# A gated linear-recurrence mixer: where exponent products, head norms and the first output unit are issued

**Trace summary.** One profiled execution on the slowest core, in us unless ns is written; L12 is line 12 of the kernel. 1 busy time (PEld: TensorE's weight loads), 2 busy tenths in 40 slices (PEclk: granted clock), 3 DMA queues, 4 the chain that ended last, 5 costly groups with the idle time before them and its releaser, 6 DMA issues.

```text
span 2814.1 us, 35829 instructions
## 1 busy us (share of the span) xinstructions
PE 2723.7 (97%) x14090; PEld 2230.1 (79%) x14090; DVE 1186.9 (42%) x1915; ACT 936.8 (33%) x1305; POOL 921.2 (33%) x221
## 2 busy tenths in 40 slices
PE   8998999999999999999999999999998999999997
PEld 7887788888788877888877778888876777888886
DVE  6556444253522225101259733614433563361542
ACT  3353422222533334222244524212234543421222
POOL 2220244443332223344432123444432112344441
PEclk9999999999999999999999999999999999999999
DMA  7520334443222212233221012222221111222221
GB/s 302 187 113 37 127 134 164 180 164 120 86 68 70 80 46 75 93 101 103 76 89 69 31 53 102 93 97 97 93 80 49 42 46 54 103 90 100 94 96 54
DMA packets 44173, 271.43 MB, mean 96 GB/s; under 512 B 5087, under 2 KB 8695, under 8 KB 15896
## 3 DMA queue, kind: packets, MB, share of 16 engines
q1 hardware_dynamic: 40032, 266.23, 26.9%
q10 hardware_dynamic: 4024, 3.54, 0.6%
HBM read 267.62 MB, written 2.13 MB: 96 GB/s over the span
## 4 chain that ended last, share of the span: by engine, by line
PE 68%; issue 23%; POOL 4%; DVE 3%; ACT 1%; POOLq 0%; DVEq 0%; ACTq 0%
PE lin L709 19%; PE lin L710 19%; PE lin L711 19%; POOL wlo L674 4%; PE bank L1216 2%; PE lin L1196 2%; PE bank L843 1%; PE bank L1208 1%; PE bank L868 1%; PE bank L1495 0%; PE bank L1372 0%; PE lin L851 0%; DVE tmp L2900 0%; PE bank L1352 0%; PE bank L1183 0%
## 5 line engine op out<-in xcount | busy, mean ns | idle before, releaser
L674 POOL TENSOR_TENSOR wlo<-raw,whi 128x2048 fp32r<-128x2048 f32 (+3 forms) x213 | 920.8, 4323 | 1854.2 <-ACT whi L1667 1854.2
L709 PE MATMUL lin<-hhi,whi 128*128 128x512 f32 x1976 | 782.6, 396 | 11.5 <-DVE hlo L2416 2.6
L711 PE MATMUL lin<-hhi,wlo 128*128 128x512 f32 x1976 | 770.5, 390 | 0.0
L710 PE MATMUL lin<-hlo,whi 128*128 128x512 f32 x1976 | 770.2, 390 | 0.0
L1667 ACT ACTIVATE whi<-raw 128x2048 fp32r<-128x2048 f32 (+3 forms) x213 | 384.2, 1804 | 963.9 <-PE lin L711 900.8
L709 PEld LDWEIGHTS lin<-hhi,whi 128*128 128x128 f32 x1976 | 371.5, 188 | 101.2 <-issue 10.2
L709 PE MATMUL lin<-ghi,whi 128*128 128x512 f32 x1120 | 441.1, 394 | 3.0 <-DVE sq L2856 1.2
L710 PE MATMUL lin<-glo,whi 128*128 128x512 f32 x1120 | 437.0, 390 | 0.0
L711 PE MATMUL lin<-ghi,wlo 128*128 128x512 f32 x1120 | 436.6, 390 | 0.0
L711 PEld LDWEIGHTS lin<-hhi,wlo 128*128 128x128 f32 x1976 | 371.3, 188 | 78.8
L710 PEld LDWEIGHTS lin<-hlo,whi 128*128 128x128 f32 x1976 | 371.7, 188 | 74.8 <-issue 1.2
(11 more groups left out here) (450 smaller groups left out, 2843.6 us busy)
## 6 DMA issues: line engine op xcount, KB each, us to landing
raw<-in_w SPq DMA_DIRECT2D x171, 1024.0 KB, 4.9
adw_a<-in_ada SPq DMA_DIRECT2D x30, 1024.0 KB, 4.9
adw_b<-in_ada SPq DMA_DIRECT2D x18, 1024.0 KB, 6.4
raw<-in_w SPq DMA_DIRECT2D x20, 768.0 KB, 4.4
raw<-in_w SPq DMA_DIRECT2D x16, 640.0 KB, 3.9
raw<-in_w SPq DMA_DIRECT2D x6, 512.0 KB, 3.5
x<-in_x SPq DMA_DIRECT2D x1, 2048.0 KB, 17.0
out<-x SPq DMA_DIRECT2D x8, 256.0 KB, 2.0
```

What stands on the lines that cost most here:

```text
L674: nc.gpsimd.tensor_tensor(wlo[:, slot, 0:size], raw[:, slot, 0:size], whi[:, slot, 0:size].bitcast(F32), ALU.subtract).then_inc(s.wlo_ok, 1)
L709: pe.matmul(dst, lh, rh, start=first, stop=False)
L710: pe.matmul(dst, lh, rl, start=False, stop=False)
L711: return pe.matmul(dst, ll, rh, start=False, stop=last)
```

**Old kernel.**

| what | value |
|---|---|
| time, median of 3 (lowest, highest) | 2809.45 us (2808.03, 2814.86) |
| span of the profiled execution | 2814.1 us |
| profiled execution | its span, above; device times are listed for the three runs alone |
| busy: PE, DVE, ACT, POOL | 97%, 42%, 33%, 33% |
| chain that ended last, by engine | PE 68%, issue 23%, POOL 4%, DVE 3%, ACT 1% |
| window 180 to 360 us: PE busy, granted clock | 162.26 us of 180.00, 0.98 |
| window 192 to 213 us: PE, DVE, ACT busy | 18.68, 15.17, 8.43 us of 21.00 |

**Computes.**

```python
def hgrn2_mixer(q_raw, f_raw, v_raw, g_raw, lb, out_gain):
    q = silu(q_raw)
    log_f = logaddexp(log(lb), log1p(-lb) + log_sigmoid(f_raw))
    k = (1.0 - lb) * sigmoid(-f_raw)
    def step(state, inp):                      # over chunks of the sequence
        o_inter = einsum('bhtk,bhkv->bhtv', qt * exp(bt), state)      # bt = cumsum(log_f)
        a = causal(einsum(qt, exp(bt_t - bt_s), kt))
        o_intra = einsum('bhts,bhsv->bhtv', a, vt)
        state = exp(b_last) * state + einsum('bhsk,bhsv->bhkv', kt * exp(b_last - bt), vt)
        return state, o_inter + o_intra
    o = rms_norm(o, out_gain) * silu(g_raw)    # norm over the 128 values of a head, per token
    return o

y = concatenate([pool_mixer(...), hgrn2_mixer(...)]) @ hyb_w_out      # 1024 x 1024
x = x + gate * rms_norm(y, g_post)
```

**Modification.** The third group of a head's exponent pairs is issued in that head, and the first two groups of the next head are issued one pair at a time between the levels. The norms of heads 0 to 2 are no longer taken in the head behind each: their sums of squares are gathered as single columns in one bank, one square root and one reciprocal serve all three, and the rest is done in the last head, with the high part now copied by ScalarE. The first unit of the output projection is issued chunk by chunk (`out_part`) in the last head and behind it. Semaphore and tile names are added for it. A split of a weight unit moves from ahead of the last value tile to behind the first four exponentials, and three small operations on VectorE move to the end of the mixer.

```diff
...
 
-                def exponents(h, g):
-
-                    if g == 0:
+                def exponent(h, g, t):
+
+                    if h == HGRN_H:
+                        return
+                    if g == t == 0:
                         pe.wait_ge(s.lfh_ok, h + 1)
                         pe.wait_ge(s.lfl_ok, h + 1)
-                    w = wx[:, 384 * g:384 * g + 384]
-                    for t in range(TT):
-                        i = 12 * h + 4 * g + t
-                        if i >= 2:
-                            pe.wait_ge(s.e_ok, i - 1)
-                        bank = LB[i % 2]
-                        pe.matmul(bank[:, 0:384], lfh[:, h, t, :], w, start=True, stop=False)
-                        pe.matmul(bank[:, 0:384], lfl[:, h, t, :], w, start=False, stop=True).then_inc(s.e_mm, 1)
+                    w, i = wx[:, 384 * g:384 * g + 384], 12 * h + 4 * g + t
+                    if i >= 2:
+                        pe.wait_ge(s.e_ok, i - 1)
+                    bank = LB[i % 2]
+                    pe.matmul(bank[:, 0:384], lfh[:, h, t, :], w, start=True, stop=False)
+                    pe.matmul(bank[:, 0:384], lfl[:, h, t, :], w, start=False, stop=True).then_inc(s.e_mm, 1)
+
+                def out_part(c, after=None):
+
+                    if c == 0:
+                        pe.wait_ge(s.wlo_ok, n.up(s.wlo_ok))
+                        pe.wait_ge(s.e_ok, 12 * HGRN_H)
+                        bank_free()
+                        bank_free()
+                    pe.wait_ge(s.y_ok, c + 1)
+                    for t in range(2):
+                        at = c * 256 + t * P
+                        mm = three(LB[(st.tile + t) % 4][:, :], whi[:, st.u % 2, at:at + P], wlo[:, st.u % 2, at:at + P],
+                                   *hidden(c), c == 0, c == DC - 1)
+                        if c == DC - 1:
+                            mm.then_inc(s.mm, 1)
 
...
                     pe.wait_ge(s.osq_ok, h + 1)
-                    if h:
-                        pe.wait_ge(s.rb_rd, h)
-                    column_sums(LB[3], sq[:, 0, :], True, True).then_inc(s.os_mm, 1)
+                    if h == HGRN_H - 1:
+                        pe.wait_ge(s.y_ok, 5)
+                    for t in range(TT):
+                        mm = pe.matmul(LB[3][:, 4 * h + t:4 * h + t + 1], sq[:, 0, t * P:(t + 1) * P], ones[:, 0:1],
+                                       start=True, stop=True)
+                    mm.then_inc(s.os_mm, 1)
 
                 def norm_rows(h):
 
-                    pe.wait_ge(s.r4_ok, h + 1)
-                    spread(LB[3], r4).then_inc(s.rb_mm, 1)
+                    if h == 0:
+                        pe.wait_ge(s.r4_ok, 1)
+                    elif h == 1:
+                        pe.wait_ge(s.og_ok, HGRN_H - 1)
+                    elif h == 2:
+                        pe.wait_ge(s.st_ok, HGRN_H)
+                    else:
+                        pe.wait_ge(s.r4_ok, 2)
+                        pe.wait_ge(s.y_ok, 6)
+                    spread((LB[3], B6, B7, B6)[h], r16[:, 4 * h:4 * h + 4]).then_inc(s.rb_mm, 1)
 
                 pe.wait_ge(s.ev_a, n.at(s.ev_a) + 4)
                 pe.wait_ge(s.wx_ok, 1)
-                for g in range(3):
-                    exponents(0, g)
+                for g in range(2):
+                    for t in range(TT):
+                        exponent(0, g, t)
                 for h in range(HGRN_H):
-                    ob, hv = (B6, LB[2])[h % 2], slice(h * P, (h + 1) * P)
+                    ob, hv, last = (B6, LB[2])[h % 2], slice(h * P, (h + 1) * P), h == HGRN_H - 1
                     level(h, 0)
+                    exponent(h, 2, 0)
                     pe.wait_ge(s.kd_ok, h + 1)
...
                     mm.then_inc(s.kt_mm, 1)
+                    exponent(h, 2, 1)
                     level(h, 1)
+                    exponent(h, 2, 2)
                     pe.wait_ge(s.kt_ok, h + 1)
                     for t in range(TT - 1):
                         mm = pe.matmul(B7[:, t * P:(t + 1) * P], zkt[:, t, :], zv[:, t, hv], start=True, stop=True)
                     mm.then_inc(s.st_mm, 1)
+                    exponent(h, 2, 3)
                     level(h, 2)
+                    exponent(h + 1, 0, 0)
                     if h:
                         norm_columns(h - 1)
-                    if h < HGRN_H - 1:
-                        exponents(h + 1, 0)
+                    exponent(h + 1, 0, 1)
+                    if last:
+                        out_part(0)
                     level(h, 3)
-                    if h:
-                        norm_rows(h - 1)
+                    exponent(h + 1, 0, 2)
+                    if last:
+                        norm_rows(0)
+                    exponent(h + 1, 0, 3)
                     pe.wait_ge(s.st_ok, h + 1)
...
                     mm.then_inc(s.oz_mm, 1)
-                    level(h, 4)
-                    if h < HGRN_H - 1:
-                        exponents(h + 1, 1)
-                    for l in range(5, 8):
+                    for l in range(4, 8):
                         level(h, l)
+                        exponent(h + 1, 1, l - 4)
+                        if last and l < 6:
+                            norm_rows(l - 3)
+                        if last and l < 7:
+                            out_part(l - 3)
                     pe.wait_ge(s.a_rd, 8 * h + 8)
                     for t in range(TT):
                         tk = slice(t * P, (t + 1) * P)
                         mm = pe.matmul(ob[:, tk], zv[:, t, hv], za[h % 2][:, tk], start=False, stop=(t == TT - 1))
                     mm.then_inc(s.o_mm, 1)
-                    if h < HGRN_H - 1:
-                        exponents(h + 1, 2)
+                out_part(4)
                 norm_columns(HGRN_H - 1)
+                out_part(5)
                 norm_rows(HGRN_H - 1)
-                switch(s.ev_a)
+                out_part(6)
+                out_part(7)
+                st.u, st.tile = st.u + 1, st.tile + 2
+                n.up(s.y_ok, DC)
                 pe.wait_ge(s.og_ok, HGRN_H)
-                pe.wait_ge(s.rb_rd, HGRN_H)
-                lin(4, hidden, s.y_ok, sums_after)
+                for t in range(2):
+                    sums_after(t)
+                lin(3, hidden, None, lambda t: sums_after(t + 2))
                 root_rows(2)
...
                     act.activation(zk[:, h, :], zk[:, h, :], ACT.Exp).then_inc(s.zk_ok, 1)
-                tokens(zv, 1)
-
-                def exponents(h, g):
-
-                    for t in range(TT):
+                for t in range(TT):
+                    act.wait_ge(s.mm, n.up(s.mm))
+                    act.activation(zv[:, t, 256:512], LB[(tile[0] + t) % 4][:, 0:256], ACT.Copy).then_inc(s.ev_a, 1)
+                    n.up(s.ev_a)
+                tile[0] += TT
+
+                def exponents(h, g, ts=range(TT)):
+
+                    for t in ts:
                         i = 12 * h + 4 * g + t
...
 
-                def root_columns(h):
-
-                    act.wait_ge(s.os_mm, h + 1)
-                    act.activation(r4, sums_of(LB[3]), ACT.Sqrt, bias=eps_rms, scale=1.0 / P).then_inc(s.rt_ok, 1)
-
-                for g in range(3):
-                    exponents(0, g)
+                def root_columns(first, end):
+
+                    act.wait_ge(s.os_mm, end)
+                    act.activation(r16[:, 4 * first:4 * end], LB[3][:, 4 * first:4 * end], ACT.Sqrt, bias=eps_rms, scale=1.0 / P)\
+                        .then_inc(s.rt_ok, 1)
+
+                def normed_high(h):
+
+                    act.wait_ge(s.on_ok, h + 1)
+                    act.activation(hidden(4 + h)[0], (LB[3], B6, B7, B6)[h][:, :], ACT.Copy).then_inc(s.oh_ok, 1)
+
+                exponents(0, 0)
+                split_next()
+                exponents(0, 1)
                 for h in range(HGRN_H):
+                    exponents(h, 2, (0,))
                     act.wait_ge(s.kt_mm, h + 1)
                     act.activation(zkt[:, :, :], B7[:, :].rearrange("p (t k) -> p t k", t=TT), ACT.Copy).then_inc(s.kt_ok, 1)
-                    if h:
-                        root_columns(h - 1)
+                    exponents(h, 2, (1, 2, 3))
                     if h < HGRN_H - 1:
                         exponents(h + 1, 0)
                         exponents(h + 1, 1)
+                    else:
+                        load_root()
+                        root_columns(0, HGRN_H - 1)
+                        for k in range(HGRN_H - 1):
+                            normed_high(k)
                     act.wait_ge(s.o_mm, h + 1)
                     act.activation(sq[:, 0, :], (B6, LB[2])[h % 2][:, :], ACT.Square).then_inc(s.osq_ok, 1)
-                    if h < HGRN_H - 1:
-                        exponents(h + 1, 2)
-                root_columns(HGRN_H - 1)
+                root_columns(HGRN_H - 1, HGRN_H)
+                normed_high(HGRN_H - 1)
                 out_tiles(4, 2)
...
```

(51 more changed lines are left out.)

**Effect.** The edit hardly moved the run time (-0.19%).

The changed kernel takes 2806.49 us (median of 9 runs, 2803.49 to 2810.1), the kernel before 2812.25 us in the same runs: a ratio of 0.9981, with an interval of 0.9973 to 0.999. It was measured again later: 2804.82 us against 2811.19 us, ratio 0.9978 (0.9969 to 0.9988). So the change saves about 0.2%, some 6 us, where 10 us was forecast and more than 0.3% was thought the likeliest.

The account below looks back on a forecast made before the run. TensorE was taken to wait on partners in the recurrence; 8 us from heads 1 and 2, 4 us from start and head 0 and the early first unit, less a 5 us stall, gave 10 us saved: 2799.5 us, range 2793 to 2806.

Parts of the forecast that it names:

- the stall: Behind the third output tile, TensorE waits some 5 us for ScalarE's square, held up by the late load of unit 12.
- Heads 1 and 2: In the recurrence, each of these heads gets 4.0 us shorter, 8 us together, from heads starting 20.8 us apart.
- The waits for exponentials: TensorE's waits for ScalarE's exponentials, 5.1 us in all; each of heads 1 and 2 loses about 2.0 us of them.
- the 0.7 us ahead of level 7: A TensorE wait in each of heads 1 and 2 that an exponent pair now fills, 0.7 us a head.
- the norm rows' 0.9 us: Norm rows move out of each of heads 1 and 2, saving 0.9 us a head.
- The 0.4 us for the column sums: Column sums in each of heads 1 and 2 save 0.4 us a head.
- Start and head 0: 4 us saved: the 1.9 us value-tile wait and four pairs go, against the moved weight split and GpSimd's low part.
- Eighth chunk: Last input chunk of the output projection, counted at about 267 instead of 273.7 us, with the last head starting at 239.
- from the eighth chunk to the end of the second unit: In the output projection, 18 us including a wait of some 5 us; the second unit ends near 285 instead of 295.3 us.
- its way to slower: Single pairs cost more than they hide, GpSimd slows VectorE, the stall drops the clock: 2819 us; chance 0.05 of over 0.3% slower.
- The rest of the program is unchanged: Outside the recurrence and the first two output units nothing changes, so the 10 us saved there is the whole saving.

**Why the prediction was wrong in its size.**

Here the stretch is the time from the last value tile ahead of the recurrence to the end of the output projection, by traces; the kernel before took 139.97 us for it, the changed kernel 131.58 us in its first trace and 132.68 us in its second.

The main cause of the measured outcome: the change makes the recurrence and the first output unit 17 us shorter (8.4 us kept, 6.0 and 2.6 us lost again), and a weight load that is issued only once the last of the projection's eight input chunks is counted gives half of it back, through a 6.0 us wait of TensorE and 2.6 us of half clock behind it. ScalarE has to split the loaded weights before it takes the square that TensorE waits for. With the loads of the third and fourth output unit moved ahead of that count, and nothing else, the changed kernel took 2795.68 us, 0.9936 of the kernel before (0.992 to 0.9953), where it takes 0.9981 (0.9973 to 0.999) without. The same move in the kernel before did nothing (ratio 0.9999, 0.9989 to 1.0009).

The forecast was 10 us saved, with the stall named at some 5 us; measured were about 6 us by the medians and 8.4 and 7.3 us by the stretch in two traces. The direction and the chain of the stall (late load, split, square, TensorE) were right; the time put on it was too small. Point by point:

- **Heads 1 and 2, 4.0 us each forecast: 4.9 us each.** They are 15.9 us apart instead of 20.8. The waits for exponentials, 2.0 us a head, and the 0.7 us ahead of level 7 went, and the norm rows' 0.9 us moved, as forecast. The 0.4 us for the column sums did not come: with one column each instead of 128 they took 0.81 us against 0.82. In their place came two terms that were not in the sum: the wait ahead of a head's last product fell from 0.8 to 0.5 us, and a level followed by an exponent pair takes 0.81 us where levels in a row take 0.89. Part of the old waits were ScalarE's two table loads a head for the square root, 1.28 us each, of which the changed kernel has one in all, in its last head. The Trainium skill, ScalarE: Activation LUTs, section "What ACT_TABLE_LOAD costs", puts such a load at about 1283 ns and adds a drain; the trace, with 1.28 us, agrees on the load.
- **Start and head 0, 4 us forecast: 4.7 us in one trace, 3.1 us in the other.** Head 1 begins 23.5 us behind the last value tile instead of 28.1, and 25.1 us in the second trace (204.89 - 179.81). The kernel before had 3.4 us of half clock in this part (184.7 to 188.1 us), the second trace of the changed kernel too (190.6 to 194.0 us), the first had none: so that the first trace came out above 4 us and not below it was luck of the clock. GpSimd's low part did block VectorE: one operand product took 5.04 us, and TensorE waited 1.98 us. With the split of the weight unit put back to its old place that product took 0.69 us and head 1 began 0.9 us sooner, in one run. The Trainium skill, SBUF — State Buffer, section "SBUF: two separate sides", says that VectorE, with two inputs in SBUF, and a GpSimd operation that reads SBUF share one port pair as a lock: the one that starts first has it for its whole instruction, and the other is blocked. The trace agrees: the product ends at 190.72 us, 0.55 us behind the low part (190.17 us).
- **Eighth chunk 6.7 us sooner forecast: 8.6 us** against the last value tile (83.5 instead of 92.2 us), and 7.1 us in the second trace (85.1 us). The four parts of the output unit and the norms in the last head made the last head 28.3 us long from its start to the eighth chunk, with 28 forecast; the surplus is that of the heads before it, 1.8 us of it from heads 1 and 2. The kernel before lost up to 1.7 us each in two pieces of half clock ahead of its eighth chunk (184.7 to 188.1 and 263.2 to 266.6 us), which no term of the forecast held.
- **The step that failed: from the eighth chunk to the end of the second unit, 18 us forecast, 22.05 us measured** (263.91 to 285.96 us). Two terms were too small. The raw data of the third output unit was taken to land 9.8 us behind the eighth chunk, as the same load did in the kernel before; it was there after 11.1 us. With it the wait, "some 5 us", became 6.0 us. And behind the wait the sum put nothing on the clock, although the forecast named it in its way to slower: granted 0.50 up to 282.7 us, 2.6 us. Together these are 3.9 of the 4.05 us. The load's latency behind the chunk was sized from a run in which it was hidden; the clock's price was left out without a reason. With matmuls that nobody reads in the wait, the clock stayed at 1.00 and the work behind it took 6.1 instead of 8.5 us.
- **"The rest of the program is unchanged"** holds for the instructions but not for the clock. Each trace has several pieces of half clock of 3.4 us or more, some at about the same place in every trace, some not; the kernel before has them as well. The first trace's 8.4 us lies just above the interval of the medians (2.8 to 7.6 us), the second trace's 7.3 us inside that of its own runs (3.4 to 8.7 us). The granted clock recorded for each run says where most of the rest went. Its mean is 0.9907 in the changed kernel, in both sets (9 and 10 runs), against 0.9919 and 0.9924 in the kernel before (13 and 19 runs) and 0.9928 with the early load. An estimate from these: 0.0012 to 0.0017 of 2810 us, 3 to 5 us of clock time more than before, of which the 6.8 us at half clock at the wait are 3.4. The profiled run of the kernel before stood at 0.991, and the two pieces of half clock in its stretch, 3.4 us of clock time, offset in the traces what the changed kernel loses at the wait. Its span of 2814.1 us is long for that kernel, which is why the two spans lie 10.6 us apart and the medians 5.8. Which pieces a typical run has, and where, was not traced, so the last 1 to 2 us stay open.
- **The range, 2793 to 2806 us, missed by 0.5 us.** It hung on the earlier median of the kernel before, 2809.45 us of three runs, which is 2812.25 us over nine. A base 2.8 us higher would have moved the range over the measured time, so the range was missed by the base as much as by the saving.

Was the early first unit worth doing? Not as it stands. With the unit issued behind the last head and the load left late the kernel took 2801.5 us, ratio 0.9956 (0.994 to 0.9973), and its stretch was 2.6 and 3.7 us shorter than the two of the changed kernel. Only beside the early load does the early unit pay: 4.4 us by the traces, 5.8 us by the medians.

**What to carry to other kernels.**

When work is pulled forward, look for each load whose issue is tied to an event that the work used to follow: the load's latency was hidden by what has been moved away. Where an engine runs in program order, put what needs a late load behind what others wait for; here a square for a sum stood behind a split of weights. A wait of TensorE of several us is to be priced with the clock behind it, from a row of the same kernel.

**What the runs showed of the hardware.**

- One VectorE product of two SBUF operands of 128x512 fp32, 0.69 us alone, took 5.04 us when it started 0.3 us behind a 4.76 us subtraction on GpSimd.
- TensorE's granted clock fell to 0.50, its 1.2 GHz level, inside an idle time of 6.0 us, and came back 5.3 us after that idle time had ended. It held 1.00 where 10.63 us of unread matmuls filled the same place, with the other engines doing the same work. Waits of 1.9 to 2.0 us are not alike: half clock followed within 2 us of the end of both waits of the kernel before (1.93 and 1.94 us) and of that in head 0 in the second trace of the changed kernel (1.97 us), and not of the same wait in its first (1.98 us).
- The same 1 MB load, issued behind two others of 1 MB, was taken up 11.0 to 11.4 us after the eighth chunk in the four traces with the late load and the early first unit, at 418 GB/s in one window of that time. In the kernel before it landed 9.8 us behind that chunk (8.9 us after issue), and with the first unit behind the last head 9.1 us after issue; why it is longer with the early unit is not shown.
- Column sums of one column instead of 128 took as long (0.81 against 0.82 us for eight instructions).
- A matmul of fp32 operands and 256 columns runs as two instructions of 0.22 us; 24 took 10.63 us where half was planned.
